# Rounded and remainder weights interleaved in one ring, stationary tiles read with a step of 8 bytes

**Profile.** How to read it: one execution, slowest core, us unless ns; L and a number is a source line. 1 busy time by engine, 2 the same in 40 slices (tenths; PEclk the granted TensorE clock), 3 DMA queues, 4 the chain that set the end, 5 groups by cost and what they waited for, 6 DMA issues and landing times.

```text
span 4916.6 us, 78844 instructions
## 1 busy us (share of the span) xinstructions
PE 4838.2 (98%) x32224; PEld 4723.2 (96%) x32224; DVE 3264.3 (66%) x4242; ACT 1497.5 (30%) x2899; POOL 2844.3 (58%) x1650
## 2 busy tenths in 40 slices
PE   8999999999999999999999999999999999999998
PEld 8999999999998879998999999999999999999998
DVE  5877777774423534217577777666666899999855
ACT  5333333332423432102312126666662000000001
POOL 7200000003333435555277879998997999999976
PEclk9999999999999999999999999999999999999999
DMA  7334334335343536523444449999998888888852
GB/s 275 116 126 131 126 127 128 124 127 149 107 155 127 205 131 229 186 91 128 131 141 141 141 157 333 337 335 336 335 333 295 302 315 305 305 313 302 314 181 104
DMA packets 343207, 1013.06 MB, mean 206 GB/s; under 512 B 39728, under 2 KB 132112, under 8 KB 307232
## 3 DMA queue, kind: packets, MB, share of 16 engines
q1 hardware_dynamic: 165776, 526.23, 32.0%
q0 software_dynamic: 36864, 268.45, 14.5%
q10 hardware_dynamic: 140208, 213.34, 12.1%
HBM read 882.26 MB, written 126.76 MB: 205 GB/s over the span
## 4 chain that ended last, share of the span: by engine, by line
PE 91%; DVE 4%; DMA 2%; ACT 1%; POOL 1%; issue 1%; ACTq 0%; POOLq 0%; DVEq 0%; SPq 0%
PE ps L248 21%; PE ps L252 21%; PE ps L250 21%; PE ps L761 7%; PE ps L762 7%; PE ps L760 7%; PE ps L2821 1%; PE ps L1153 1%; PE ps L1593 1%; PE ps L1170 1%; DMA ex_gate<-gate 0%; DVE in_sums L681 0%; PE ps L1559 0%; PE ps L2516 0%; PE ps L1856 0%
## 5 line engine op out<-in xcount | busy, mean ns | idle before, releaser
L218 POOL TENSOR_SCALAR w_hi<-w_raw 128x1024 fp32r<-128x1024 f32 x678 | 788.7, 1163 | 1908.5 <-PE ps L762 1079.7
L221 POOL TENSOR_TENSOR w_lo<-w_raw,w_hi 128x1024 fp32r<-128x1024 f32 x678 | 1695.8, 2501 | 56.5
L248 PE MATMUL ps<-h_hi,w_hi 128*128 128x416 f32 (+1 forms) x3552 | 1051.1, 330 | 1.0 <-ACT later_beside L410 1.0
L252 PE MATMUL ps<-h_hi,w_lo 128*128 128x416 f32 (+1 forms) x3552 | 1034.3, 326 | 0.0
L250 PE MATMUL ps<-h_lo,w_hi 128*128 128x416 f32 (+1 forms) x3552 | 1026.4, 323 | 0.0
L248 PE MATMUL ps<-ex_c_hi,w_hi 128*128 128x416 f32 x2048 | 719.4, 351 | 4.5 <-DVE ex_y L3121 2.5
L252 PE MATMUL ps<-ex_c_hi,w_lo 128*128 128x416 f32 x2048 | 723.8, 353 | 0.0
L250 PE MATMUL ps<-ex_c_lo,w_hi 128*128 128x416 f32 x2048 | 716.2, 350 | 0.0
L248 PEld LDWEIGHTS ps<-h_hi,w_hi 128*128 128x128 f32 x3552 | 622.8, 188 | 8.9 <-issue 4.8
L250 PEld LDWEIGHTS ps<-h_lo,w_hi 128*128 128x128 f32 x3552 | 622.2, 188 | 6.2
L252 PEld LDWEIGHTS ps<-h_hi,w_lo 128*128 128x128 f32 x3552 | 619.9, 188 | 2.4
(11 more groups left out here) (373 smaller groups left out, 9258.2 us busy)
## 6 DMA issues: line engine op xcount, KB each, us to landing
w_raw<-weights SPq DMA_DIRECT2D x906, 512.0 KB, 4.0
up<-up_out ACTq DMA_DIRECT2D x128, 208.0 KB, 6.6
gate<-g_sb_g ACTq DMA_DIRECT2D x13, 2048.0 KB, 13.4
proj<-rows_out ACTq DMA_DIRECT2D x97, 272.0 KB, 2.9
ex_up<-up ACTq DMA_DIRECT2D x16, 832.0 KB, 6.9
ex_gate<-gate ACTq DMA_DIRECT2D x16, 832.0 KB, 16.9
sp_first<-proj ACTq DMA_DIRECT2D x48, 272.0 KB, 3.6
sp_first<-up ACTq DMA_DIRECT2D x15, 832.0 KB, 7.2
```

Source lines behind the costliest of these rows:

```text
L218: pool.tensor_scalar(self.whi[:, to, :], self.raw[:, slot, :], 1.0, 1.0, ALU.mult, ALU.mult).then_inc(self.hi_done, 1)
L221: pool.tensor_tensor(self.wlo[:, to, :], self.raw[:, slot, :], self.whi[:, to, :].bitcast(F32), ALU.subtract).then_inc(self.split_done, 1)
L248: pe.matmul(acc, hi, x, start=first, stop=False)
L252: mm = pe.matmul(acc, lo, x, start=False, stop=last)
```

**Old kernel.**

- measured time, median: 4913.26 us
- span of the profiled execution: 4916.6 us
- PE (matmuls) busy: 4838.2 us, 98%, 32224 instructions
- PEld (weight loads) busy: 4723.2 us, 96%, 32224 instructions
- DVE (VectorE) busy: 3264.3 us, 66%
- ACT (ScalarE) busy: 1497.5 us, 30%
- POOL (GpSimd) busy: 2844.3 us, 58%
- chain that ended last: PE 91%, DVE 4%, DMA 2%

**Computes.**

```python
y, mk, mv, kn, vn, S = mixer_prompt(rmsnorm(xp, g_mix[l]), mem_prompt, w_in[l], ...)
xp = xp + y                      # gated linear attention, sliding window, memory; then w_out
xp = xp + peer(rmsnorm(xp, g_ffn[l]), w_peer_q[l], g_peer_q[l], peer_keys[l], peer_u[l], peer_v[l])

def peer(h, w_q, g_q, sub_keys, u_tab, v_tab):
    ...
    u = jnp.take(u_tab, it, axis=0)      # 16384 experts, 8 heads x 16 of them per token
    vsel = jnp.take(v_tab, it, axis=0)
    a = jnp.einsum('td,tkd->tk', xt, u)
    c = gt * jax.nn.gelu(a, approximate=False)
    return jnp.einsum('tk,tkd->td', c, vsel)
```

**Patch.** The two rings `w_hi` and `w_lo` become one, with the two parts of each element side by side. Every writer and reader of them goes through a view with a step of two elements (8 bytes). Instructions, their order and their semaphores stay as they are, and the ring takes the same space.

```diff
-        self.whi = ctx.enter_context(nc.sbuf_tensor("w_hi", [P, RING, PIECE], F32R))
-        self.wlo = ctx.enter_context(nc.sbuf_tensor("w_lo", [P, RING, PIECE], F32R))
+        self.halves = ctx.enter_context(nc.sbuf_tensor("w_halves", [P, RING, PIECE, 2], F32R))
...
+    def whi(self, slot):
+        return self.halves[:, slot, :, 0]
+
+    def wlo(self, slot):
+        return self.halves[:, slot, :, 1]
+
+    def stationary(self, slot, kk):
+
+        at = slice(kk * P, (kk + 1) * P)
+        return self.halves[:, slot, at, 0], self.halves[:, slot, at, 1]
+
...
-        pool.tensor_scalar(self.whi[:, to, :], self.raw[:, slot, :], 1.0, 1.0, ALU.mult,
+        pool.tensor_scalar(self.whi(to), self.raw[:, slot, :], 1.0, 1.0, ALU.mult,
                            ALU.mult).then_inc(self.hi_done, 1)
         pool.wait_ge(self.hi_done, i + 1)
-        pool.tensor_tensor(self.wlo[:, to, :], self.raw[:, slot, :],
-                           self.whi[:, to, :].bitcast(F32), ALU.subtract).then_inc(self.split_done, 1)
+        pool.tensor_tensor(self.wlo(to), self.raw[:, slot, :],
+                           self.whi(to).bitcast(F32), ALU.subtract).then_inc(self.split_done, 1)
...
-            hi = self.whi[:, at, kk * P:(kk + 1) * P]
-            lo = self.wlo[:, at, kk * P:(kk + 1) * P]
+            hi, lo = self.stationary(at, kk)
...
-        act.activation(self.core.whi[:, self.slot(p, n), :], self.source(name), ACT.Copy
+        act.activation(self.core.whi(self.slot(p, n)), self.source(name), ACT.Copy
...
-        dve.tensor_tensor(self.core.wlo[:, slot, :], self.source(name), self.core.whi[:, slot, :].bitcast(F32),
+        dve.tensor_tensor(self.core.wlo(slot), self.source(name), self.core.whi(slot).bitcast(F32),
                           ALU.subtract).then_inc(self.did_weights(f"lo_{name}", n)[0], 1)
```

**Outcome.** The edit cost 0.56% of the run time.

The changed kernel took 4942.21 us (median of 3 runs, 4939.57 to 4943.44) against 4913.26 before: a ratio of 1.0056, with a 95% interval of 1.0042 to 1.007, or 29 us more. Its profiled execution has a span of 4941.6 us.

A forecast was written before the change was run, and what follows sets the result against it. TensorE was taken to bound the kernel throughout, 98% of the span busy, with GpSimd in the experts second. With no instruction, byte or wait removed and gaps assumed free, the terms summed to zero: 4916 us, range 4900 to 5100.

The forecast's parts named there:

- no change: Whole kernel: likeliest case, 4916 us; time within 0.2% of before, chance 0.50.
- no price: Stepped loads on TensorE: if a gap costs the load nothing, the sum is zero; 4916 us.
- slower loads: TensorE: a load slower by 10 ns would cost 5 ns over about 17,000 matmuls, 85 us.
- dearer splits: GpSimd: stepped operands make both splits a quarter longer, so it sets the pace; about 5180 us.
- Weight loads: free: TensorE: two hits in a 16-byte line suffice for full speed, so stepped loads may add nothing.
- 5 ns of room: TensorE at 272 columns: a load of 118 to 121 ns against one matmul per 125 ns.
- Room of 22 us in 500: GpSimd in the experts: busy 478.4 of 500 us, so 21.6 us remain before it sets the pace.
- the prediction's sum: GpSimd in the experts: added split time per 500 us, less 22 of room, over some 1700 us.

**Why the prediction looked at the right engine and still took no change as likeliest.**

The main cause: writing and reading back the weights with a step of 8 bytes makes GpSimd's rounding of a piece (128 x 1024 weights) 74 ns longer (median 1061 to 1135 ns) and its remainder 42 ns longer (2406 to 2448). In the experts GpSimd has next to nothing to spare, so this goes into its pace, and the gathers of expert rows, which stand between the splits in its queue, go out late. VectorE waits for them (6.2 us before, 72.5 after, in the experts) and TensorE for VectorE. With the step on the splits alone the kernel took 4943.49 us; with the step on the loads alone 4911.38; the changed kernel 4942.21; the kernel before 4913.26.

The forecast range of 4900 to 5100 us holds the measured time by its width. The prediction's own sums gave 4916 us (no price), 85 us more (slower loads) and 5180 (dearer splits), and none of them is the 29 us that came. It gave 0.50 to no change and 0.42 to slower; it came out slower, by 0.6%.

- **Weight loads: free, as predicted.** The prediction read the spacing of matmuls as set by the moving columns, with room in the load of about 65 ns at 416 columns and 5 ns at 272. The load's record grew by 7 ns, from 188 to 195, and the spacing at 272 columns stayed (3187 matmuls in 400 us where there had been 3190). With only the loads stepped the kernel took 0.9991 of the time before (0.9981 to 1.0001). The Trainium skill, SBUF — State Buffer, under Door 1, has two hits in a 16-byte line as enough for full speed, which is what a step of 8 bytes leaves. For the time of the loads this case agrees (0.9991); for GpSimd's rounding, whose writes have the same step, it does not (1061 to 1135 ns). Two things in the reading itself were off. At 416 columns the spacing fell from 188.5 to 187.4 ns (1061 and 1067 matmuls in 200 us), so the columns alone don't set it. And that 5 ns of room would be enough for 7 ns was not shown beforehand: the 118 and 121 ns it came from are upper bounds of a load's own time.
- **No price for the step on GpSimd in the likeliest case: this step failed.** The prediction put 4916 us on free operands and gave 5180 us to splits a quarter longer. The step costs 116 ns of 3467 per piece, 3%, between the two. The Trainium skill, GPSIMD Engine Reference, section 7, charges reads only for steps above 8 bytes. The remainder, which reads and writes at exactly 8, got 2% longer, so nothing here speaks against that rule; but rounding, which only writes with the step, got 7% longer, and the rule is silent on writes.
- **Room of 22 us in 500: misread, and this is why so small a price showed.** GpSimd was busy for 478.4 of 500 us in the experts, and the rest was taken for slack. That rest was 9.3 us ahead of 111 remainders, 10.4 ahead of 69 gathers and 2.0 ahead of the roundings: pauses of about 0.08 us before a remainder and 0.15 before a gather, which stayed when the pace got tight (9.1, 10.4 and 1.8). By the prediction's sum even the true price, 111 times 0.116 or 12.9 us per 500, would have vanished in that room. In truth there was hardly any. From the start of one remainder (at 4000.1 us) to the 111th after it GpSimd took 503.5 us, 4.54 a piece, where TensorE needs 24 matmuls, at 2649 in 500 us 4.53 us, so the two were level. For the same pieces GpSimd took 512.4 us in the changed kernel, 0.08 more a piece, and 518.0 with its split lengthened by 0.15 us without a step, 0.13 more. Nearly all of the added time came through, so the room was, as an estimate from these times, some 0.03 us a piece, 3 to 4 us in 500.
- **The size, worked out again.** At 0.08 us more a piece, the 231 pieces that GpSimd splits in the experts would come to some 18 us. Matmul by matmul TensorE falls 13 us behind from the start of the experts to the end, and 7 in the gates (the stage ahead of the experts, from 3100 us on), where GpSimd's wait for TensorE went from 36.0 to 9.0 us. So the sum is rough, and it speaks for the experts alone, where about half of the loss lies. Two runs show better that the loss follows GpSimd's time: with the split lengthened by 0.15 us a piece without any step the kernel took 4948.53 us, 35 more than before; with 64 of 1024 columns of the remainder left out of the changed kernel it took 4912.45.
- **The way to TensorE was not in the prediction.** It spoke of GpSimd setting the pace and named no wait by which TensorE would feel it. In the experts TensorE never waits for a split on record; it waits for VectorE, 11.1 us for operands (2.6 before) and 10.8 for sums to be emptied (3.7 before), by the weight loads' rows. In the gates it waits 10.3 us for operands of ScalarE, where it had waited for no other engine before. By the traces it is the gathers that carry the delay in the experts; no run moved them out of GpSimd's queue, so that link is read and not tried, and for the gates it was not followed step by step.
- **Left open:** 4.5 us of the changed kernel's loss lie before 3100 us, where GpSimd has time. With the loads alone stepped TensorE is 3.9 us behind there as well, and 4.5 ahead at its last matmul, so the loads may cost a little early and give it back at 416 columns. These amounts are of the size by which single executions differ (4907.47 to 4914.21 us with the loads alone), and were not followed.

**What to carry to other kernels.**

Before calling an engine's idle time room, see what ends it: pauses that come with each instruction are not room, and an engine at 96% can be at its pace already. A layout that is free for the engine that reads it still has to be priced on every engine that writes it, and the price counts where that engine is level with the bottleneck. Work queued behind the priced instruction (here the gathers) can carry the delay to an engine that never waits for the priced result.

**What the runs showed of the hardware.**

**The step has a different price on each writer.** GpSimd's rounding got 74 ns longer. ScalarE's rounding of a piece, `w_hi<-in_sums`, went from a mean of 1061 to 1142 ns, and back to 1063 with only the loads stepped. VectorE's remainder, which reads and writes with the step, went from 1226 to 1227. Which part of GpSimd's instruction pays was not taken apart.

**Stepped loads, longer on record, let matmuls follow one another a little faster** at 416 columns. From 3800 to 4000 us, undisturbed in both, first the kernel before, then the changed one (the columns as in the windows above):

```profile
3800.00:4000.00 200.00, 200.00 (x1061) 198.17 (x1060) 177.03 (x158) 12.73 (x23) 190.48 (x117) 1.00 0.85 304
```

```profile
3800.00:4000.00 200.00, 200.00 (x1067) 200.00 (x1066) 174.88 (x162) 11.07 (x20) 191.58 (x114) 1.00 0.86 307
```

It is 1067 matmuls against 1061, 0.6%, and the loads have no gaps left between them (200.00 us busy against 198.17). The kernel with only the loads stepped also has 1067, and the one with only the splits stepped 1061. At 272 columns there is no such gain, and the ratio of 0.9991 with only the loads stepped is not separable from none.

**A stall of TensorE can cost more than its own length.** After the idle 0.83 us before 4213.64 and 2.10 us before 4218.27 the granted clock fell to the lower of its two levels, 1.2 GHz, for a short stretch; three windows of the changed kernel around that:

```profile
4213.00:4219.00 6.00, 3.26 (x16) 2.92 (x17) 6.00 (x7) 0.00 (x0) 5.89 (x4) 1.00 0.83 295
4219.60:4223.10 3.50, 3.50 (x12) 3.35 (x11) 3.50 (x5) 0.00 (x0) 3.32 (x3) 0.52 0.49 152
4224.00:4228.00 4.00, 4.00 (x23) 4.00 (x22) 3.82 (x5) 0.56 (x1) 3.74 (x3) 1.00 0.81 290
```

At a granted clock of 0.52 there are 12 matmuls in 3.5 us, where at the full clock there are 23 in 4: some 8 matmuls fewer, about 1.5 us on top of the 2.9 us of stall. Two more such stretches of 3.4 us lie in the experts, from 4441.6 us (after 0.57 and 2.37 us idle) and from 4660.1 (after 3.32), both at a clock of 0.50; the kernel before has 1.00 from 3800 to 4780 us. Not every stall is followed by one: with the split lengthened without a step TensorE idled for 15.5 us from 3800 to 4780 us, and the clock stayed at 1.00.
